# Loading each unit of a weight stream as two transfers of alternate partitions, with at most three of them on order

## The chip, the cores and the metric

The kernel runs on the 8 cores of one Trainium2 chip, all with the same program and no traffic between them. Each core computes 32 of the 256 tokens' results and reads all weights itself. The time is device microseconds of the slowest core. Four cores make a die (0 to 3, 4 to 7). The figures of a profile come from one execution; unless another core is named they are of core 0, the slowest.

## What is computed

One decoder block for 256 tokens of width 1024: a mixer (sparse attention whose keys an indexer picks, beside a retention group) and a feed-forward part that picks 16 of 16384 one-neuron experts per head for 8 heads. Both are modulated by a condition vector `c`. Cut to what matters:

```python
mod = silu(c) @ w_ada + b_ada                       # 6 x 1024: shifts, scales, gates
h = rmsnorm(x, norm_mix_g) * (1 + sc_m) + sh_m
proj = h @ w_in                                     # queries, keys, values, indexer, retention
mixed = concat(dsa_attention(...), retention_group(...)) @ w_out
x = x + gt_m * mixed

h = rmsnorm(x, norm_ffn_g) * (1 + sc_f) + sh_f
qry = h @ w_pq
v1, i1 = top_k(qry_1 @ sub_keys_1, 16); v2, i2 = top_k(qry_2 @ sub_keys_2, 16)
top_s, eid = top_k(v1 + v2, 16)                     # 16 experts per head and token
act = gelu(dot(u_emb[eid], h))
x = x + gt_f * sum(softmax(top_s) * act * v_emb[eid])
return rmsnorm(x, norm_final_g)
```

All arithmetic is in float32, so the weights that one core reads are large: 50 MiB of matrices and then 32 MiB of expert rows.

## The kernel before

**The stream.** The weight matrices lie in HBM as `stream`, 50 units of 128 partitions x 2048 floats, 8 KB per partition and 1 MiB per unit (rows in HBM are 256 bytes apart beyond their 8 KB). `STREAM` (lines 56 to 58) gives the order: the columns of `w_ada` for the mixer, the parts of `w_in` with three further blocks of `w_ada` between them (`modT`), `w_out`, `w_pq`, and the first part of the last gate. In SBUF the units go round a ring of 14 slots (`RING`, `unit(n)`). Each slot has a semaphore, `slot_loaded[s]`.

**Who asks for it.** SyncE's queue does little else than this loop (lines 294 to 302). For unit n it waits until the unit that last held the slot has been used (line 297), then until unit n - 4 has landed (`AHEAD = 4`, line 299), and issues one transfer of all 128 partitions (line 302). Ahead of unit 8 it issues the small table `tab` (line 301). After unit 49 nothing is left to it but a half of the output's store.

**Who uses it.** PE multiplies with most units; its helper `loaded(n)` (lines 746 to 747) waits for the slot's semaphore, and the last product that reads a unit counts up `units_used`. VectorE uses the `modT` units in `row_modulation` (lines 519 to 530): a product with the row `c_row` and a sum, two per unit, counted in `mod_units_used`.

**What follows.** When the first experts of a token row are known (`eid`, line 677), GpSimd orders 32 indirect gathers of 128 rows of 8 KB each (`u_emb` and `v_emb` side by side), lines 319 to 326, into the same ring: gather j takes the slot of unit 50 + j and waits until its former content has been used. Behind them it orders five pieces of the last gate's weights. VectorE takes the dot product with each gathered row (line 725), ScalarE the gelu (line 439), VectorE a weight matrix (line 716), PE the weighted sum (line 1055). A short tail follows the last piece: the gate, the residual sum, the last norm, the store.

**Other transfers.** At the start ScalarE's queue loads `xT` (1 MiB) into `h`, and GpSimd's the small `in_cols`, `rows` and `kiwi`; `keys_in` (1 MiB) comes on ScalarE's queue at 127 us.

Of the kernel before, what the change touches and what calls it, by code (L numbers as in the profile page):

```python
# [23 lines left out]
P = 128  # L24
# [22 lines left out]
UNIT = 2048  # L47
PITCH = UNIT + 64
RING = 14
# [21 lines left out]

TAIL = N_UNITS + N_GATHERS
TAIL_K = KC // 2
AHEAD = 4

EIDS_AT = (0, PTOP // 2, PTOP)

# [15 lines left out]
def build(nc, own_in, xT, stream, gate_whole, gate_halves, keys_in, rows_in, cols_in, kiwi_in, tables, experts, out):  # L93
    with ExitStack() as ctx:
# [3 lines left out]
        def sem(name):  # L98
            return ctx.enter_context(nc.semaphore(name))
# [94 lines left out]
        def unit(n):  # L194
            return ring[n % RING]
# [9 lines left out]
        def used(n):  # L205

            pe, count = USER[n] if n < N_UNITS else (True, PE_UNITS + n - N_UNITS + 1)
            return units_used if pe else mod_units_used, count
# [23 lines left out]
        rows_cleared, rows_loaded, cols_loaded = sem("rows_cleared"), sem("rows_loaded"), sem("cols_loaded")  # L232
        kiwi_loaded, tab_loaded = sem("kiwi_loaded"), sem("tab_loaded")
        keys_loaded = sem("keys_loaded")
        slot_loaded = [sem(f"slot_loaded{s}") for s in range(RING)]
        gathered = [sem(f"gathered{s}") for s in range(RING)]
        tail_loaded = [sem(f"tail_loaded{k}") for k in range(TAIL_K, KC)]
        last_loaded = sem("last_loaded")
# [44 lines left out]
        x2_squares, x2_sums, x2_root = sem("x2_squares"), sem("x2_sums"), sem("x2_root")  # L283
        out_ready, stored = sem("out_ready"), sem("stored")

        def gather_landed(e, j):
            e.wait_ge(gathered[j % RING], 16 * (j // RING + 1))

# [2 lines left out]
        @block.sync  # L291
        def _(sp):
            sp.dma_start(own[:], own_in).then_inc(own_loaded, 16)
            for n in range(N_UNITS):
                if n >= RING:

                    sp.wait_ge(*used(n - RING))
                if n >= AHEAD:
                    sp.wait_ge(slot_loaded[(n - AHEAD) % RING], 16 * ((n - AHEAD) // RING + 1))
                if n == FIRST_UNIT["in", "qi"]:  # L300
                    sp.dma_start(tab[:], tables).then_inc(tab_loaded, 16)
                sp.dma_start(unit(n)[:], stream[n, :, 0:UNIT]).then_inc(slot_loaded[n % RING], 16)  # L302
            sp.wait_ge(out_ready, 1)
            sp.dma_start(out[:, 0:P], wide_junk[:, 0:P]).then_inc(stored, 16)
            sp.wait_ge(stored, 32)
# [141 lines left out]
        def _(e):  # L447
# [71 lines left out]
            def row_modulation(i):  # L519

                for k in range(KC):
                    n = FIRST_UNIT["modT", ROW_MODS[i]] + k // 2
                    if k % 2 == 0:
                        e.wait_ge(slot_loaded[n % RING], 16 * (n // RING + 1))
                    w = unit(n)[:, D * (k % 2):D * (k % 2) + D]
                    last = e.tensor_tensor_reduce(w, w, c_row[:], 1.0, 0.0, ALU.mult, ALU.add, mod_col[:, i, k:k + 1])  # L526
                    if k % 2:
                        last.then_inc(mod_units_used, 1)
                e.wait_ge(*used(n))
                e.tensor_tensor(mod_col[:, i, :], mod_col[:, i, :], in_cols[:, 1 + i, :], ALU.add).then_inc(mod_col_ready, 1)  # L530
# [35 lines left out]
            rotate_query("qi")  # L566
            place_query("qi")
            row_modulation(0)


# [11 lines left out]
            for _ in range(TOPK // 8):  # L582
# [16 lines left out]
                            ALU.mult).then_inc(prob_ready, 1)  # L599

            row_modulation(1)

            e.wait_ge(kT_ready["ka"], TC)
            rotate_keys("kr", RET_H, 64)
            rotate_query("qr")
            row_modulation(2)
            e.wait_ge(inner_ready, 1)
            e.scalar_tensor_tensor(out=inner[:], in0=ps[:, INNER, 0:T], scalar=float(RET_D) ** -0.5, in1=decay[:],
# [111 lines left out]
            for j in range(N_GATHERS):  # L720
                n = N_UNITS + j
                gather_landed(e, j)
                if j:
                    e.wait_ge(dot_ready, j)
                e.tensor_tensor_reduce(u_prod, unit(n)[:, 0:D], h_spread, 1.0, 0.0, ALU.mult, ALU.add,  # L725
                                       dots[:, j:j + 1]).then_inc(dot_ready, 1)
                if j:
                    weigh(j - 1)
# [10 lines left out]
            for i in range(2):  # L739
                half = slice(P * i, P * i + P)  # L740
# [3 lines left out]
        @block.tensor  # L744
        def _(e):
            def loaded(n):
                e.wait_ge(slot_loaded[n % RING], 16 * (n // RING + 1))

            def quarter(g):
                return slice(TO * g, TO * g + TO)  # L750
# [198 lines left out]
            for hd in range(ATT_H):  # L949
                half = slice(ATT_D * (hd % 2), ATT_D * (hd % 2) + ATT_D)  # L950
# [38 lines left out]
            for k in range(KC):  # L989
                n = FIRST_UNIT["out", 0] + k // 2  # L990
# [29 lines left out]
            for q in range(QUADS):  # L1020
                for k in range(KC):
                    n = FIRST_UNIT["pq", q] + k // 2
# [24 lines left out]
            for j in range(N_GATHERS):  # L1047
                n = N_UNITS + j
                if j == N_GATHERS - 1:
                    gate_block(TAIL_K)  # L1050
                gather_landed(e, j)
                e.wait_ge(lhs_ready, j + 1)
                for dq in range(G):
                    first = D + DQ * dq
                    last = e.matmul(ps[quarter(dq), EXPERTS, 0:DQ], lhs[j % LHS_RING][:], unit(n)[:, first:first + DQ],  # L1055
                                    start=(j == 0), stop=(j == N_GATHERS - 1))
                last.then_inc(units_used, 1)
# [102 lines left out]
```

## Time and profile before

| | us |
|---|---|
| median of 3 runs | 285.06 (283.99 to 285.35) |
| the profiled execution, its own time | 286.15 |
| its span, first to last instruction, core 0 | 284.1 |
| spans of all cores | 280.6 to 284.1 |
| busy on core 0: PE, VectorE, ScalarE, GpSimd | 172.8, 137.1, 38.0, 39.4 |
| read from HBM on core 0 | 90.74 MB |

The page divides the span in 40 slices of 7.1 us. In the row of DMA each digit is the busy share of the core's 16 DMA engines in tenths, 9 being 90% or more; the row GB/s is what they moved. A table of stretches gives the same for any window, share and GB/s in its last two columns. A row on a DMA issue gives the median time from issue to landing. PEq, DVEq and SPq are the engines' queues, in which waits and issues stand that are no work of the engine.

### The profile page before, as it was taken

How to read it: one execution, taken by the hardware profiler on the slowest of the kernel's cores; microseconds unless marked ns; L12 is line 12 of the kernel's file. 1: busy time of each engine (PE TensorE's matmuls, PEld its weight loads, DVE VectorE, ACT ScalarE, POOL GpSimd, SP SyncE). 2: the span in 40 equal slices, each digit the busy share in tenths (PEclk: the TensorE clock that was granted, in tenths of full speed). 3: DMA queues.
4: the chain of work that ended last, by engine and by line, in shares of the span. 5: the costliest groups of instructions: out<-in, count | busy, mean ns of one | idle time of the engine just before them, and what ended most of it. 6: DMA issues, size and time to landing. Idle time of an engine off the chain costs nothing.

```text
span 284.1 us, 3446 instructions; the slowest of 8 cores (280.6 to 284.1 us)
## 1 busy us (share of the span) xinstructions
PE 172.8 (61%) x1348; PEld 80.4 (28%) x1348; DVE 137.1 (48%) x357; ACT 38.0 (13%) x94; POOL 39.4 (14%) x47
## 2 busy tenths in 40 slices
PE   0884589995999999967358526407533343333353
PEld 0741146434643464533134203101000000000021
DVE  4141023099953988714030760799544444444533
ACT  2430030000104000132002000221000000000020
POOL 3000000000000000000000276207631453100000
PEclk9995559996899999997758955555555555555557
DMA  6999999999999999999999999999999999999940
GB/s 158 317 319 340 340 334 347 334 341 331 349 341 339 332 344 339 336 340 330 331 345 339 347 323 326 355 336 337 336 337 344 332 345 336 322 332 334 350 183 20
DMA packets 13423, 91.08 MB, mean 321 GB/s; under 512 B 1664, under 2 KB 2064, under 8 KB 2656
## 3 DMA queue, kind: packets, MB, share of 16 engines
q1 hardware_dynamic: 7632, 52.71, 54.9%
q0 software_dynamic: 5344, 36.01, 37.2%
q10 hardware_dynamic: 432, 2.16, 2.6%
q8 instruction: 10, 0.16, 0.2%
q14 instruction: 5, 0.04, 0.0%
HBM read 90.74 MB, written 0.13 MB: 320 GB/s over the span
## 4 chain that ended last, share of the span: by engine, by line
DMA 64%; PE 16%; another core or an unknown queue 7%; DVE 6%; issue 3%; POOL 2%; ACT 1%; SPq 1%; DVEq 0%
DMA ring<-stream 39%; DMA ring<-experts,eid 25%; PE ps L825 5%; PE ps L876 2%; POOL ring L324 2%; PE ps L1027 2%; PE ps L1055 1%; PE ps L1014 1%; PE ps L773 1%; PE ps L833 1%; DVE shared L725 1%; ACT shared L340 1%; SPq L302 1%; PE ps L997 1%
## 5 line engine op out<-in xcount | busy, mean ns | idle before, releaser
L1055 PE MATMUL ps<-ring,lhs 128*32 128x256 f32 x256 | 34.6, 630 | 61.5 <-DVE lhs L716 60.6
L324 POOL DMA_INDIRECT ring<-experts,eid x32 | 34.0, 1062 | 198.0 <-DVE eid L677 158.3
L725 DVE CUSTOM_DVE_ANT_0 shared<-ring,shared 128x1024 f32<-128x1024 f32 x32 | 39.3, 1227 | 40.0 <-DMA ring<-experts,eid 39.8
L825 PE MATMUL ps<-ring,h 128*128 128x512 f32 x128 | 56.2, 595 | 0.0
L1055 PEld LDWEIGHTS ps<-ring,lhs 128*32 128x32 f32 x256 | 7.6, 140 | 88.3 <-issue 88.3
L825 PEld LDWEIGHTS ps<-ring,h 128*128 128x128 f32 x128 | 23.8, 190 | 28.2 <-issue 28.1
L526 DVE CUSTOM_DVE_ANT_0 ring<-ring,c_row 128x1024 f32<-128x1024 f32 x24 | 28.0, 1221 | 3.0 <-DMA ring<-stream 3.0
L767 PE MATMUL ps<-ring,c_col 128*32 128x256 f32 x128 | 12.7, 539 | 8.4 <-DMA ring<-stream 8.4
L439 ACT ACTIVATE gelus<-dots 128x1 f32<-128x1 f32 x32 | 6.5, 203 | 80.6 <-DVE dots L725 80.6
L340 ACT ACTIVATE shared<-ps 128x512 f32<-128x512 f32 (+1 forms) x16 | 7.8, 516 | 70.3 <-PE ps L833 25.2
L1027 PE MATMUL ps<-ring,hfT 128*32 128x256 f32 x128 | 9.9, 453 | 5.1 <-DMA ring<-stream 5.1
L815 PE MATMUL ps<-ring,h 128*32 128x128 f32 x256 | 9.4, 300 | 5.8 <-DMA ring<-stream 5.8
L649 DVE MAX8 val<-shared 128x8 f32<-128x128 f32 x4 | 1.1, 285 | 21.6 <-ACT shared L340 21.6
L815 PEld LDWEIGHTS ps<-ring,h 128*32 128x32 f32 x256 | 7.5, 119 | 7.5 <-DMA ring<-stream 3.9
L716 DVE TENSOR_SCALAR lhs<-same_token,gelus,pick_gate 128x32 f32<-128x32 f32 x32 | 9.5, 298 | 0.1
L997 PE MATMUL ps<-ring,mixT 128*32 128x256 f32 x64 | 6.6, 568 | 4.7 <-DMA ring<-stream 4.7
L773 PE MATMUL ps<-ring,c_col 128*32 128x256 f32 x64 | 8.2, 580 | 2.1 <-issue 2.1
L767 PEld LDWEIGHTS ps<-ring,c_col 128*32 128x32 f32 x128 | 4.4, 140 | 16.1 <-DMA ring<-stream 12.9
L493 DVE TENSOR_TENSOR mix_scale<-ps,in_cols 128x8 f32<-128x8 f32 x1 | 0.2, 167 | 16.7 <-PE ps L833 16.7
L838 PE MATMUL ps<-ident,c_col 128*128 128x128 f32 x16 | 3.8, 429 | 6.7 <-DVE c_col L469 6.7
L1027 PEld LDWEIGHTS ps<-ring,hfT 128*32 128x32 f32 x128 | 4.2, 125 | 10.2 <-DMA ring<-stream 6.9
L480 DVE RECIPROCAL rstd<-rstd 128x256 f32<-128x256 f32 x1 | 1.8, 1753 | 10.0 <-ACT rstd L357 10.0
(210 smaller groups left out, 170.6 us busy)
## 6 DMA issues: line engine op xcount, KB each, us to landing
ring<-stream SPq DMA_DIRECT2D x50, 1024.0 KB, 12.6
ring<-gate_whole POOLq DMA_DIRECT2D x3, 512.0 KB, 35.7
h<-xT ACTq DMA_DIRECT2D x1, 1024.0 KB, 7.4
h<-keys_in ACTq DMA_DIRECT2D x1, 1024.0 KB, 11.9
ring<-experts,eid POOLq DMA_INDIRECT x32, 34.2
ring<-gate_halves POOLq DMA_DIRECT2D x2, 256.0 KB, 35.8
kiwi<-kiwi_in POOLq DMA_DIRECT2D x1, 288.0 KB, 10.8
tab<-tables SPq DMA_DIRECT2D x1, 192.0 KB, 9.9
```

Source lines behind the costliest of these rows:

```text
L324: pool.indirect_dma_start(out=unit(n)[:], out_offset=None, in_=experts, in_offset=bass.IndirectOffsetOnAxis(ap=eid[:, j:j + 1], axis=0)).t ...
L340: e.activation(to, source, ACT.Copy).then_inc(done, 1)
L526: last = e.tensor_tensor_reduce(w, w, c_row[:], 1.0, 0.0, ALU.mult, ALU.add, mod_col[:, i, k:k + 1])
L716: e.tensor_scalar(lhs[j % LHS_RING][:], same_token[:, 0:TO], gelus[:, j:j + 1], gates[:, j:j + 1], ALU.mult, ALU.mult).then_inc(lhs_ready, 1)
L725: e.tensor_tensor_reduce(u_prod, unit(n)[:, 0:D], h_spread, 1.0, 0.0, ALU.mult, ALU.add, dots[:, j:j + 1]).then_inc(dot_ready, 1)
L767: last = e.matmul(ps[quarter(dq), MOD[m], 0:DQ], c_col[:, k:k + 1].to_broadcast([P, TO]), unit(n)[:, first:first + DQ], start=(k == 0), st ...
L773: return e.matmul(ps[quarter(dq), MOD[GT_F], 0:DQ], c_col[:, k:k + 1].to_broadcast([P, TO]), w, **flags)
L815: last = e.matmul(ps[quarter(g), bank, 0:P], own(k), block_w[:, P * g:P * g + P], start=(k == 0), stop=(k == KC - 1))
L825: last = e.matmul(ps[:, banks[c], :], h[:, k, P * c:P * c + P], block_w, start=(k == 0), stop=(k == KC - 1))
L997: last = e.matmul(ps[quarter(dq), MIXED, 0:DQ], mixT[:, k, :], unit(n)[:, first:first + DQ], start=(k == 0), stop=(k == KC - 1))
L1027: last = e.matmul(ps[quarter(g), QRY[q], 0:2 * P], hfT[:, k % 2, TO * (k // 2):TO * (k // 2) + TO], unit(n)[:, first:first + 2 * P], start ...
L1055: last = e.matmul(ps[quarter(dq), EXPERTS, 0:DQ], lhs[j % LHS_RING][:], unit(n)[:, first:first + DQ], start=(j == 0), stop=(j == N_GATHERS ...
```

## The change

A unit is loaded by two transfers. The first takes the even partitions (`unit(n)[0:P:2, :]` from `stream[n, 0:P:2, ...]`), the second the odd ones; each moves 64 rows of 8 KB, 512 KiB. The semaphores per slot give way to two sets of four, `half_loaded[odd][n % 4]`. SyncE now counts on order in halves: ahead of half `PARTS * n + odd` it waits for the half that lies three back (`PARTS_AHEAD = 3`), so three halves, 1.5 MiB, are on order at most, where it was four units, 4 MiB. The wait for the free slot stays ahead of a unit's first half. PE and VectorE wait for both halves of a unit (`unit_landed`). Sizes, places in SBUF, order of units and all arithmetic stay.

```diff
--- before.py
+++ after.py
@@ -71,7 +71,9 @@
 
 TAIL = N_UNITS + N_GATHERS
 TAIL_K = KC // 2
-AHEAD = 4
+PARTS = 2
+PARTS_AHEAD = 3
+UNIT_SEMS = 4
 
 EIDS_AT = (0, PTOP // 2, PTOP)
 
@@ -232,7 +234,7 @@
         rows_cleared, rows_loaded, cols_loaded = sem("rows_cleared"), sem("rows_loaded"), sem("cols_loaded")
         kiwi_loaded, tab_loaded = sem("kiwi_loaded"), sem("tab_loaded")
         keys_loaded = sem("keys_loaded")
-        slot_loaded = [sem(f"slot_loaded{s}") for s in range(RING)]
+        half_loaded = [[sem(f"half{odd}_loaded{s}") for s in range(UNIT_SEMS)] for odd in range(PARTS)]
         gathered = [sem(f"gathered{s}") for s in range(RING)]
         tail_loaded = [sem(f"tail_loaded{k}") for k in range(TAIL_K, KC)]
         last_loaded = sem("last_loaded")
@@ -283,6 +285,13 @@
         x2_squares, x2_sums, x2_root = sem("x2_squares"), sem("x2_sums"), sem("x2_root")
         out_ready, stored = sem("out_ready"), sem("stored")
 
+        def half_landed(e, n, odd):
+            e.wait_ge(half_loaded[odd][n % UNIT_SEMS], 16 * (n // UNIT_SEMS + 1))
+
+        def unit_landed(e, n):
+            for odd in range(PARTS):
+                half_landed(e, n, odd)
+
         def gather_landed(e, j):
             e.wait_ge(gathered[j % RING], 16 * (j // RING + 1))
 
@@ -295,11 +304,14 @@
                 if n >= RING:
 
                     sp.wait_ge(*used(n - RING))
-                if n >= AHEAD:
-                    sp.wait_ge(slot_loaded[(n - AHEAD) % RING], 16 * ((n - AHEAD) // RING + 1))
                 if n == FIRST_UNIT["in", "qi"]:
                     sp.dma_start(tab[:], tables).then_inc(tab_loaded, 16)
-                sp.dma_start(unit(n)[:], stream[n, :, 0:UNIT]).then_inc(slot_loaded[n % RING], 16)
+                for odd in range(PARTS):
+                    before = PARTS * n + odd - PARTS_AHEAD
+                    if before >= 0:
+                        half_landed(sp, before // PARTS, before % PARTS)
+                    sp.dma_start(unit(n)[odd:P:PARTS, :], stream[n, odd:P:PARTS, 0:UNIT]
+                                 ).then_inc(half_loaded[odd][n % UNIT_SEMS], 16)
             sp.wait_ge(out_ready, 1)
             sp.dma_start(out[:, 0:P], wide_junk[:, 0:P]).then_inc(stored, 16)
             sp.wait_ge(stored, 32)
@@ -521,7 +533,7 @@
                 for k in range(KC):
                     n = FIRST_UNIT["modT", ROW_MODS[i]] + k // 2
                     if k % 2 == 0:
-                        e.wait_ge(slot_loaded[n % RING], 16 * (n // RING + 1))
+                        unit_landed(e, n)
                     w = unit(n)[:, D * (k % 2):D * (k % 2) + D]
                     last = e.tensor_tensor_reduce(w, w, c_row[:], 1.0, 0.0, ALU.mult, ALU.add, mod_col[:, i, k:k + 1])
                     if k % 2:
@@ -744,7 +756,7 @@
         @block.tensor
         def _(e):
             def loaded(n):
-                e.wait_ge(slot_loaded[n % RING], 16 * (n // RING + 1))
+                unit_landed(e, n)
 
             def quarter(g):
                 return slice(TO * g, TO * g + TO)
```

SyncE's queue, at the start of the stream. `ring4` is slot 4 of the ring, `slot_loaded0` the semaphore of slot 0. Before:

```order
L302 DMA ring1<-stream 128x2048
L302 DMA ring2<-stream 128x2048
L302 DMA ring3<-stream 128x2048
L302 DMA ring4<-stream 128x2048 [waits slot_loaded0]
L302 DMA ring5<-stream 128x2048 [waits slot_loaded1]
L302 DMA ring6<-stream 128x2048 [waits slot_loaded2]
L302 DMA ring7<-stream 128x2048 [waits slot_loaded3]
L301 DMA tab<-tables 128x384 [waits slot_loaded4]
L302 DMA ring8<-stream 128x2048
```

After, where `half1_loaded0` is the semaphore of the odd half of units 0, 4, 8 and so on:

```order
L313 DMA ring0<-stream 64x2048 x2
L313 DMA ring1<-stream 64x2048
L313 DMA ring1<-stream 64x2048 [waits half0_loaded0]
L313 DMA ring2<-stream 64x2048 [waits half1_loaded0]
L313 DMA ring2<-stream 64x2048 [waits half0_loaded1]
L313 DMA ring3<-stream 64x2048 [waits half1_loaded1]
...
L313 DMA ring6<-stream 64x2048 [waits half0_loaded1]
L313 DMA ring7<-stream 64x2048 [waits half1_loaded1]
L313 DMA ring7<-stream 64x2048 [waits half0_loaded2]
L308 DMA tab<-tables 128x384
L313 DMA ring8<-stream 64x2048 [waits half1_loaded2]
L313 DMA ring8<-stream 64x2048 [waits half0_loaded3]
```

Each unit's issue has become two, and each of them waits for the half three places earlier; `tab` still stands between units 7 and 8, but the wait for a landing that stood with it has gone to the issue behind it.

VectorE, at the first `modT` block (units 12 to 15, `row_modulation`), before:

```order
L526 ISA ring12,mod_col<-ring12,c_row 128x1024 [waits slot_loaded12]
...
L526 ISA ring12,mod_col<-ring12,c_row 128x1024
...
L526 ISA ring13,mod_col<-ring13,c_row 128x1024 [waits slot_loaded13]
...
L526 ISA ring13,mod_col<-ring13,c_row 128x1024
...
L526 ISA ring0,mod_col<-ring0,c_row 128x1024 [waits slot_loaded0]
...
L530 TENSOR_TENSOR mod_col<-mod_col,in_cols 128x8 [waits mod_units_used]
```

And after:

```order
L538 ISA ring12,mod_col<-ring12,c_row 128x1024 [waits half1_loaded0,half0_loaded0]
...
L538 ISA ring12,mod_col<-ring12,c_row 128x1024
...
L538 ISA ring13,mod_col<-ring13,c_row 128x1024 [waits half1_loaded1,half0_loaded1]
...
L538 ISA ring13,mod_col<-ring13,c_row 128x1024
...
L538 ISA ring0,mod_col<-ring0,c_row 128x1024 [waits half1_loaded2,half0_loaded2]
...
L542 TENSOR_TENSOR mod_col<-mod_col,in_cols 128x8 [waits mod_units_used]
```

The work and its order are the same; the wait ahead of each unit is for two semaphores. PE's products stand just so, with the same two waits where one was.

## Rows read from the trace of the kernel before

**Rows 1.** The page, core 0: DMA share and rate in 40 slices, packets
```profile
DMA  6999999999999999999999999999999999999940
GB/s 158 317 319 340 340 334 347 334 341 331 349 341 339 332 344 339 336 340 330 331 345 339 347 323 326 355 336 337 336 337 344 332 345 336 322 332 334 350 183 20
DMA packets 13423, 91.08 MB, mean 321 GB/s; under 512 B 1664, under 2 KB 2064, under 8 KB 2656
```

**Rows 2.** Long stretches of core 0: engines' busy us, clock, DMA share, GB/s
```profile
core 0: us, PE busy (x) PEld busy (x) DVE busy (x) ACT busy (x) POOL busy (x), PEclk, DMA share, GB/s
...
30.00:150.00 120.00, 100.60 (x710) 52.94 (x710) 61.63 (x151) 15.37 (x35) 0.00 (x0) 0.86 1.00 338
180.00:265.00 85.00, 30.27 (x229) 6.43 (x224) 49.38 (x118) 8.30 (x35) 24.42 (x24) 0.50 0.99 337
```

**Rows 3.** The page: the chain that ended last, by engine
```profile
DMA 64%; PE 16%; another core or an unknown queue 7%; DVE 6%; issue 3%; POOL 2%; ACT 1%; SPq 1%; DVEq 0%
```

**Rows 4.** Who waited for whom: us in total, times, longest
```profile
PE ps L767 <- DMA ring<-stream: 8.4, 6, 3.9
...
DVE shared L725 <- DMA ring<-experts,eid: 39.8, 23, 2.8
```

**Rows 5.** The tail of core 0: start, duration, engine, line, operation
```profile
276.99 2.09 PE L773 MATMUL ps<-ring,c_col 128*32 128x256 f32 x24
...
281.91 0.35 SPq L304 DMA_DIRECT2D out<-wide_junk  x1
```

**Rows 6.** SyncE's own waits: us in total, times, longest
```profile
SPq L299 <- DMA ring<-stream: 100.7, 36, 5.9
...
SPq L302 <- PE ps L825: 0.2, 1, 0.2
```

**Rows 7.** The page: DMA issues, KB each, median us to landing
```profile
ring<-stream SPq DMA_DIRECT2D x50, 1024.0 KB, 12.6
out<-wide_junk SPq DMA_DIRECT2D x1, 64.0 KB, 1.6
```

**Rows 8.** Line 302: duration in ns (least, median, most), first and last start
```profile
L302 SPq DMA_DIRECT2D ring<-stream x50: 327/328/1482, 1.2 to 158.5; - x50
```

**Rows 9.** The DMA queues from 282 to 284.1 us, the store of the output
```profile
DMA packets 288, 0.13 MB, mean 62 GB/s; under 512 B 32, under 2 KB 288, under 8 KB 288
...
q1 hardware_dynamic: 144, 0.07, 11.2%
```

**Rows 10.** Short stretches of core 0, columns as in group 2
```profile
4.00:6.00 2.00, 0.00 (x0) 0.00 (x0) 1.64 (x7) 0.42 (x2) 0.00 (x0) 1.00 0.79 180
...
268.00:270.00 2.00, 1.08 (x8) 0.23 (x8) 0.89 (x2) 0.09 (x1) 0.00 (x0) 0.50 0.98 348
270.00:272.00 2.00, 1.08 (x8) 0.23 (x8) 0.62 (x3) 0.20 (x1) 0.00 (x0) 0.50 0.91 320
272.00:274.00 2.00, 0.00 (x0) 0.00 (x0) 1.14 (x1) 0.00 (x0) 0.00 (x0) 0.50 0.60 231
274.00:276.00 2.00, 1.54 (x16) 0.91 (x20) 0.61 (x4) 1.49 (x2) 0.00 (x0) 0.50 0.18 74
276.00:278.00 2.00, 2.00 (x24) 1.06 (x20) 0.43 (x1) 0.00 (x0) 0.00 (x0) 0.50 0.05 18
270.00:278.00 8.00, 4.62 (x44) 2.20 (x48) 2.80 (x8) 1.69 (x3) 0.00 (x0) 0.50 0.44 161
```

**Rows 11.** The last stretch on core 4, columns as in group 2
```profile
core 4: us, PE busy (x) PEld busy (x) DVE busy (x) ACT busy (x) POOL busy (x), PEclk, DMA share, GB/s
270.00:278.00 8.00, 5.27 (x50) 2.71 (x50) 2.71 (x10) 1.75 (x3) 0.00 (x0) 0.69 0.31 117
```

**Rows 12.** Span and granted TensorE clock of three cores
```profile
core 0: 284.1 us, clock 0.713
...
core 4: 280.6 us, clock 0.728
...
core 7: 282.9 us, clock 0.726
```

## The prediction

> **What bounds the kernel now.** I read the slices of the page first. The DMA row stands at 9 from the second slice to the thirty-eighth, and the rate in it hardly moves [rows 1]. Two long stretches say the same: from 30 to 150 us, where the weight stream runs nearly alone, the DMA share is 1.00 at 338 GB/s, and from 180 to 265 us, where the expert gathers run, 0.99 at 337 GB/s [rows 2]. The chain of waits agrees: 64% of it is DMA [rows 3]. PE waits for stream units (8.4 us at the modulations) and DVE for gathered rows (39.8 us), both because bytes come no faster [rows 4]. So the kernel is 91.08 MB at some 338 GB/s, a head of a few us and a tail behind the last bytes: the last gate products start at 276.99, the store is issued at 281.91, and the change touches neither [rows 5]. What only reorders compute is worth nothing; what counts is the rate, a gap in the transfers, or the moment of the last byte.
>
> The change is in SyncE's queue. There the waits for landed units are 100.7 us at line 299 alone, those for a free ring slot 0.2 us [rows 6]. So the limit of four units on order decides when a unit is asked for, never the ring, and that stays so. A unit lands a median 12.6 us after its issue [rows 7]: four units of 3.1 us each (1.049 MB at 338 GB/s). It stands in line; the DMA engines never wait for it.
>
> **The change part by part.**
>
> Issues. 50 become 100. Each takes SyncE 0.33 us, the last of before is at 158.5 us [rows 8], so 33 us of 157, and SyncE has nothing else there: covered, cost nothing. The cover would go if an issue took over 1.55 us, what half a unit takes to move. The queue behind a waiting SyncE holds only the stream, `tab` and the last store. `tab` loses the landing it waited for and goes out right behind unit 7, an us or two earlier; its reader is PE's small product for the rotation rows, deep under the bound: 0.
>
> Waits at the users. PE and DVE wait for two semaphores in place of one, on units for which they idle anyway [rows 4]: 0. No user works on a half, since each needs all 128 partitions, so an early first half gives nothing either.
>
> Packets. The rows keep their 8 KB; 50 more transfers bring 16 completion packets each, 800 in all. The nearest price is the store at the end: 144 packets, 128 of them of 512 bytes, filled 11.2% of 16 engines over 2.1 us, so 0.112 x 16 x 2.1 / 144 = 26 ns each [rows 9]. 800 x 26 ns / 16 = 1.3 us is the upper end, nothing the lower. A completion packet is far smaller than the priced one: I take **+0.5 us**.
>
> What is on order. Before, when a unit lands, 3 units (9.3 us of work) are still on order. After, when a half lands, it is 2 halves (1.05 MB, 3.1 us). In that time SyncE must see the landing, issue, and the first bytes must flow. The trace prices this on idle engines alone: the store of 64 KB takes 1.6 us from issue to landing, its bytes included [rows 7]. That leaves a margin of 1.5 us, if all 16 engines are level. They aren't: after 270 us the shares of the 2 us stretches on core 0 are 0.91, 0.60, 0.18 and 0.05 [rows 10], that is 0.44 x 8 = 3.5 us of work for the mean engine and some 7.5 for the last. The mean engine is 4 us ahead of the last there; on core 4 the work after 270 us is only 0.31 x 8 = 2.5 us [rows 11]. An engine that is ahead by more than the margin runs dry until the last has landed its part. A gap of that kind stands at 4 to 6 us, where the first transfer runs out and the stream takes over: share 0.79, 0.4 us lost [rows 10]. Lower end nothing (the engines in front idle, the last one does not), upper end five per cent of the 150 us of stream, 7.5 us, which is one such gap at every fifth of the 97 halves that wait. Idle engines give some of it back: from 272 to 274 us, at a share of 0.60, 231 GB/s moved, 385 per full share against 338, so 14% more speed for 40% idle, a third. I take **+0.5 us**, near the lower end, because the engine that ends last is the one without the gap.
>
> Level engines. The same throttle holds the front engines back and leaves the last more of the bandwidth. If all ended together, the 8 us x 161 GB/s = 1.29 MB that core 0 moved after 270 us [rows 10] would take 3.8 us at 338 GB/s and end at 273.8 instead of about 277.5: 3.7 us is the upper end. The lower end is nothing, since behind the stream come 100 us of gathers without such a limit, in which the engines may drift apart again. With the same bytes core 0 takes 284.1 us, core 7 282.9 and core 4 280.6 [rows 12], and the kernel's time is the slowest's. I take what brings core 0 down to core 7, **-1.2 us**.
>
> The pattern. The rows go to other engines than before and are read with another step. The gathers are a trial of that: 128 rows at random places, at 337 GB/s against 338 [rows 2]. So the order of rows doesn't seem to matter: 0. The ends are 348 GB/s, which 268 to 270 us reached [rows 10], 3% of 150 us or -4.4 us, and a loss of the same kind of 5%, +7.5.
>
> The sum on the profiled execution: 284.1 + 0.5 + 0.5 - 1.2 = 283.9 of span. Its own time was 286.15, 2.05 around the span, so 285.95, and it ran 1.09 above the median of 285.06. **Forecast 284.9 us**, no difference that could be told, as 0.5% (1.4 us) is about what a measurement of this kernel can tell from none.
>
> Two rules of the Trainium skill bear on this. "DMA: Bandwidth & Descriptors" (Rules for kernel authors) says of two transfers to disjoint partition halves that one shouldn't bother, as both spray over the same 16 engines. By it the change has no gain at all, the -1.2 us falls away and the time is 286.1; the trace of before has no transfer of 64 partitions that could say. The same page (Anatomy of one DMA) puts the fixed cost of a DMA at about 2.0 us, where the store here took 1.6 with its bytes; by the page's figure the margin is 1.1 us and not 1.5, and the sum would stay.
>
> **The rivals.**
>
> Starved engines (slower). The wait for halves takes the place of the queue: if landing to first bytes on busy engines comes near 3.1 us, or the spread inside each half is above the 1.5 us of margin, all engines stand still a little in every round. For it: the 4 us of core 0. Against it: those ahead idle first, and that speeds up the rest. At a share of 0.95 over 150 us it is +7.5, less a quarter given back, on a kernel without the other gains 285.06 + 5.6 = 290.7 us. It decides from a share of 0.98 down (+2 us). Chance 0.24.
>
> A worse pattern (slower). The share stays 1.00 at fewer GB/s, as engines get in each other's way: +7.5 us, 292.5. Only the gathers speak, against it. 0.05.
>
> Levelling that lasts (faster). The spread at the end halves or better on every core: -3 us in place of -1.2, 283.0 us. For it: cores 0 and 4 differ so much that the spread looks like something a core keeps. Against it: the 100 us of gathers. 0.22.
>
> Faster packets (faster). Fewer requests in line, or the pattern, lift the rate to 348 GB/s: -4.4 us, 280.6 us. 0.11.
>
> Nothing of its kind happens, bytes over rate is all: 285.1 to 286.1, inside the forecast's case.
>
> **How the numbers follow.** The forecast's case (283.6 to 286.5) has 0.38; faster 0.22 + 0.11 = 0.33; slower 0.24 + 0.05 = 0.29. The likeliest case ends at 283.6 and 286.5; the range runs from 281.6 to 290.8 us. It takes in the levelling and all of the starved case up to its price; left out are most of the faster packets and the upper part of the slower cases, together 2 in 10.
>
> **What would show it.** Right: from 30 to 150 us a share of 0.98 or more at 335 to 341 GB/s; halves that land about 4.7 us after issue (three of 1.55); on core 0 the shares behind 270 us fall off more steeply, and it is no longer 1.2 us behind core 7. Starved engines: that share under 0.98 and more GB/s per share. A worse pattern: share 1.00 and fewer GB/s. Lasting levelling: the shares of 274 to 278 us near nothing on core 0. Faster packets: over 342 GB/s at full share. The forecast is wrong if the rate from 30 to 150 us moves by over 1% either way.

## The result, and the profile after

The changed kernel takes **316.07 us** (median of 6 runs, 313.93 to 316.97) where the kernel before, run beside it on the same chip, takes 284.87 us (6 runs, 283.99 to 285.75). The ratio is 1.108, with a 95% interval of 1.105 to 1.111: 31 us slower. The forecast was 284.9 us with a range from 281.6 to 290.8. It was wrong, and the price of its starved rival (290.7 us) was far too small as well. In experiment 4 one of the five runs, the profiled one, fell in a slower state of cores 0 to 3, so its time below is the median of the other four and its landing time that of core 5.

The page of the changed kernel, on its slowest core, core 2: the DMA share and the rate in 40 slices, the packets, the chain, and the DMA issues with their median time to landing.

```profile
DMA  7989897999898899899987899999999999999980
GB/s 208 284 259 283 278 294 220 290 291 272 250 310 260 275 291 280 280 272 287 302 266 282 279 290 279 323 323 353 336 337 344 338 339 345 339 339 320 332 324 29
DMA packets 14225, 91.11 MB, mean 290 GB/s; under 512 B 2464, under 2 KB 2864, under 8 KB 3456
...
DMA 79%; another core or an unknown queue 7%; DVE 5%; PE 4%; issue 2%; POOL 2%; ACT 1%; SPq 0%; DVEq 0%
DMA ring<-stream 56%; DMA ring<-experts,eid 23%; POOL ring L336 2%; PE ps L1067 1%; DVE shared L737 1%; PE ps L785 1%; ACT shared L352 1%; PE ps L1052 1%; PE ps L1039 0%; PE ps L845 0%; DVE shared L665 0%; DVE idx L667 0%; DVE idx L662 0%; DVE shared L687 0%
...
ring<-stream SPq DMA_DIRECT2D x100, 512.0 KB, 5.7
```

Against [rows 1], the first 25 slices have fallen from some 338 to some 280 GB/s; from the twenty-eighth on, where the gathers run and no limit holds them, the rate is the old one. The bytes are the same. DMA's part of the chain has grown from 64% [rows 3] to 79%. The same in long stretches (columns as in [rows 2]):

```profile
core 2: us, PE busy (x) PEld busy (x) DVE busy (x) ACT busy (x) POOL busy (x), PEclk, DMA share, GB/s
0.00:10.00 10.00, 3.05 (x14) 3.08 (x15) 3.91 (x18) 2.00 (x3) 2.71 (x10) 1.00 0.76 226
10.00:30.00 20.00, 12.70 (x132) 7.12 (x130) 4.04 (x2) 5.81 (x8) 0.00 (x0) 0.86 0.92 276
30.00:150.00 120.00, 103.19 (x613) 52.74 (x617) 57.53 (x137) 13.40 (x28) 0.00 (x0) 0.76 0.90 277
150.00:180.00 30.00, 17.72 (x169) 8.99 (x161) 4.18 (x15) 3.03 (x9) 0.00 (x0) 0.63 0.86 279
180.00:200.00 20.00, 9.05 (x85) 3.60 (x82) 10.10 (x46) 1.15 (x3) 9.65 (x11) 0.52 0.93 290
200.00:300.00 100.00, 37.91 (x294) 9.65 (x290) 52.33 (x126) 10.60 (x39) 28.17 (x27) 0.51 0.99 337
300.00:314.10 14.10, 5.75 (x58) 2.71 (x58) 5.24 (x15) 1.95 (x4) 0.00 (x0) 0.62 0.44 158
```

From 30 to 150 us the share is 0.90 at 277 GB/s, where it was 1.00 at 338 [rows 2]. With that the whole difference can be added up: a stretch loses its length times (338 - rate) / 338. For before the same stretches are these:

```profile
core 0: us, PE busy (x) PEld busy (x) DVE busy (x) ACT busy (x) POOL busy (x), PEclk, DMA share, GB/s
0.00:10.00 10.00, 3.27 (x15) 3.30 (x16) 3.91 (x18) 2.00 (x3) 2.71 (x10) 1.00 0.75 200
10.00:30.00 20.00, 12.90 (x135) 6.89 (x133) 4.04 (x2) 5.81 (x8) 0.00 (x0) 0.81 0.99 330
...
150.00:180.00 30.00, 18.08 (x206) 7.80 (x204) 10.96 (x51) 4.33 (x9) 12.30 (x13) 0.67 1.00 337
180.00:200.00 20.00, 7.15 (x57) 1.52 (x56) 19.24 (x56) 4.04 (x14) 6.73 (x6) 0.50 0.99 341
...
270.00:284.10 14.10, 6.08 (x58) 2.84 (x58) 4.86 (x15) 1.95 (x4) 0.00 (x0) 0.62 0.28 101
```

| stretch | lost before | lost after | difference |
|---|---|---|---|
| 0 to 10 us | 4.1 | 3.3 | -0.8 |
| 10 to 30 us | 0.5 | 3.7 | +3.2 |
| 30 to 150 us | 0.0 | 21.7 | +21.7 |
| 150 to 180 us | 0.1 | 5.2 | +5.1 |
| 180 to 200 us | -0.2 | 2.8 | +3.0 |
| the rest up to the last 14.1 us | 0.4 | 0.3 | -0.1 |
| the last 14.1 us | 9.9 | 7.5 | -2.4 |

The sum is +29.7 us, and the spans differ by 30.0 (314.1 against 284.1). So 33 us were lost while halves of units were waited for, and some 3 came back at the two ends. As both kernels move the same bytes, such a sum closes whatever the cause: it says where the time went, not why.

SyncE's own waits (us in total, times, longest) and its issues (ns least, median, most, first and last start; the last line is the time to landing) say who held the transfers back. Line 289 is the helper `half_landed`:

```profile
SPq L313 <- DMA ring<-stream: 96.1, 61, 5.9
SPq L289 <- DMA ring<-stream: 50.7, 35, 3.7
...
SPq L313 <- DVE mod_col L538: 0.5, 1, 0.5
SPq L313 <- PE ps L837: 0.3, 1, 0.3
```

```profile
L313 SPq DMA_DIRECT2D ring<-stream x100: 471/472/738, 1.2 to 202.2; - x100
...
DMA to landing us min/median/max: 4.3/5.7/12.5
```

SyncE waits for landings of the stream for 147 us; the ring (a unit not yet used by DVE or PE) holds it back for 0.8 us. The last half goes out at 202.2 us, where the last unit went out at 158.5 [rows 8]. A half lands 5.7 us after its issue. Three halves are 1.573 MB, and 1.573 MB every 5.7 us is 276 GB/s, where the window from 30 to 150 us shows 277: the rate is **what is on order divided by the round trip**. That much is arithmetic for any queue that is kept at its limit; what counts is that the round trip stays this long. At 338 GB/s the three halves are moved in 4.65 us, a whole microsecond before the first of them is reported as landed and replaced.

### The profile page after: what moved, and what is told of

The parts are those of the page before. It is cut to its first block, busy times and chain, and to the rows that moved or that the text cites. A ratio compares the mean times of both kernels' runs of the same rounds, so it can differ in the third digit from the quotient of the medians.

```text
span 314.1 us, 3539 instructions; the slowest of 8 cores (306.0 to 314.1 us)
## 1 busy us (share of the span) xinstructions
PE 189.4 (60%) x1348; PEld 87.9 (28%) x1348; DVE 137.3 (44%) x357; ACT 37.9 (12%) x94; POOL 40.5 (13%) x47
## 4 chain that ended last, share of the span: by engine, by line
DMA 79%; another core or an unknown queue 7%; DVE 5%; PE 4%; issue 2%; POOL 2%; ACT 1%; SPq 0%; DVEq 0%
DMA ring<-stream 56%; DMA ring<-experts,eid 23%; POOL ring L336 2%; PE ps L1067 1%; DVE shared L737 1%; PE ps L785 1%; ACT shared L352 1%; PE ps L1052 1%; PE ps L1039 0%; PE ps L845 0%; DVE shared L665 0%; DVE idx L667 0%; DVE idx L662 0%; DVE shared L687 0%
## 5 line engine op out<-in xcount | busy, mean ns | idle before, releaser
L837 PE MATMUL ps<-ring,h 128*128 128x512 f32 x128 | 67.6, 693 | 1.5 <-DMA ring<-stream 1.5
L336 POOL DMA_INDIRECT ring<-experts,eid x32 | 35.1, 1097 | 228.9 <-DVE eid L689 183.9
L837 PEld LDWEIGHTS ps<-ring,h 128*128 128x128 f32 x128 | 27.5, 219 | 36.5 <-issue 36.0
L779 PE MATMUL ps<-ring,c_col 128*32 128x256 f32 x128 | 12.7, 538 | 10.8 <-DMA ring<-stream 10.8
L1039 PE MATMUL ps<-ring,hfT 128*32 128x256 f32 x128 | 12.4, 537 | 10.8 <-DMA ring<-stream 10.8
L352 ACT ACTIVATE shared<-ps 128x512 f32<-128x512 f32 (+1 forms) x16 | 7.8, 516 | 85.6 <-PE ps L845 33.1
L827 PE MATMUL ps<-ring,h 128*32 128x128 f32 x256 | 10.7, 327 | 9.1 <-DMA ring<-stream 9.1
L827 PEld LDWEIGHTS ps<-ring,h 128*32 128x32 f32 x256 | 8.7, 130 | 11.2 <-issue 11.1
L785 PE MATMUL ps<-ring,c_col 128*32 128x256 f32 x64 | 6.8, 556 | 6.6 <-DMA ring<-stream 6.6
L522 DVE TENSOR_TENSOR shared<-ps,tab 128x512 f32<-128x512 f32 (+1 forms) x6 | 3.3, 557 | 9.1 <-PE ps L896 4.9
```

The costliest lines, as they stand in the source:

```text
L336: pool.indirect_dma_start(out=unit(n)[:], out_offset=None, in_=experts, in_offset=bass.IndirectOffsetOnAxis(ap=eid[:, j:j + 1], axis=0)).t ...
L352: e.activation(to, source, ACT.Copy).then_inc(done, 1)
L779: last = e.matmul(ps[quarter(dq), MOD[m], 0:DQ], c_col[:, k:k + 1].to_broadcast([P, TO]), unit(n)[:, first:first + DQ], start=(k == 0), st ...
L785: return e.matmul(ps[quarter(dq), MOD[GT_F], 0:DQ], c_col[:, k:k + 1].to_broadcast([P, TO]), w, **flags)
L827: last = e.matmul(ps[quarter(g), bank, 0:P], own(k), block_w[:, P * g:P * g + P], start=(k == 0), stop=(k == KC - 1))
L837: last = e.matmul(ps[:, banks[c], :], h[:, k, P * c:P * c + P], block_w, start=(k == 0), stop=(k == KC - 1))
```

## The experiments

The two theories at first: the halves are too few (three of 0.5 MB on order in place of four of 1 MB), or their pattern is bad (64 alternate partitions). Beside them the kernel before took 284.58 us (runs 1 to 4), 284.30 (5 to 8) and 284.35 (9 to 12), and the ratios are to these.

**1. The same halves, eight on order.** The diff is against the changed kernel.

```diff
-PARTS_AHEAD = 3
-UNIT_SEMS = 4
+PARTS_AHEAD = 8
+UNIT_SEMS = 8
```

> The changed kernel (two transfers of 64 alternate partitions per unit) with eight halves on order instead of three, that is 4 MiB as before the change. Depth theory (three halves are too few, the engines run dry): the loss of 31.2 us goes nearly whole, 285 to 288 us, DMA share 0.98 or more from 30 to 150 us at 335 GB/s or more. Pattern theory (64 alternate partitions make the packets themselves slower, 308 GB/s per full share in the stream of the changed kernel against 338 before): the share comes back to 1.00 but at 305 to 312 GB/s, which over 52 MB costs some 15 us: 298 to 302 us. If both count, the time lies near 300 and the remainder of 316 is depth.

Measured: 284.08 us, ratio 0.999 (0.997 to 1.001). The row of 30 to 150 us, on its slowest core:

```profile
30.00:150.00 120.00, 99.70 (x730) 53.85 (x726) 61.54 (x151) 16.36 (x37) 0.00 (x0) 0.89 1.00 340
```

All 31 us are back with the pattern, the 100 issues and the 800 added packets left in. The pattern is cleared, and so are issues and packets.

**2. Whole units as before, two on order.** Against before:

```diff
-AHEAD = 4
+AHEAD = 2
```

> The kernel before with whole units of 128 partitions, two on order instead of four. When a unit lands, 1 MiB is still on order, just what the changed kernel has when a half lands; the pattern is that of before. Depth theory: share near 0.90 and 300 GB/s or less in the stream, 300 to 316 us. Pattern theory: share 0.97 or more, 285 to 290 us.

Measured: 302.40 us, ratio 1.065 (1.060 to 1.069).

```profile
30.00:150.00 120.00, 97.45 (x666) 51.91 (x666) 59.29 (x144) 14.73 (x33) 0.00 (x0) 0.84 0.94 299
```

```profile
ring<-stream SPq DMA_DIRECT2D x50, 1024.0 KB, 7.0
```

The old pattern loses as well once little is on order: 2.097 MB in 7.0 us are 300 GB/s, and the window shows 299, of which 9 are `keys_in`.

**3. Halves of neighbouring partitions, eight on order.** Against the changed kernel with eight on order:

```diff
-                    sp.dma_start(unit(n)[odd:P:PARTS, :], stream[n, odd:P:PARTS, 0:UNIT]
+                    sp.dma_start(unit(n)[P // 2 * odd:P // 2 * odd + P // 2, :], stream[n, P // 2 * odd:P // 2 * odd + P // 2, 0:UNIT]
```

> Two transfers per unit of 64 partitions that lie together (0 to 63, 64 to 127), eight on order. If half units as such cost, this is as slow as the alternate halves at eight. If it is where the rows land or come from, it differs: by the ports that the Trainium skill's page SBUF describes, 64 neighbouring partitions reach half of the ports, so the stream would fall well under 300 GB/s unless the two halves in flight fill each other's gap, 300 us or far more; by a theory in which alternation itself does harm it is near 285 us.

Measured: 359.98 us, ratio 1.267 (1.263 to 1.270), the worst of the halves.

```profile
30.00:150.00 120.00, 79.64 (x488) 41.69 (x483) 45.86 (x114) 9.55 (x21) 0.00 (x0) 0.76 1.02 223
```

The share is full and the rate 223 GB/s: this is what a worse pattern looks like, and the changed kernel looks different (0.90 at 277). Such a pattern exists, but the changed kernel doesn't have it.

**4. Halves by columns (all 128 partitions, rows of 4 KB), three on order.** Against the changed kernel:

```diff
-                    sp.dma_start(unit(n)[odd:P:PARTS, :], stream[n, odd:P:PARTS, 0:UNIT]
+                    sp.dma_start(unit(n)[:, UNIT // 2 * odd:UNIT // 2 * odd + UNIT // 2], stream[n, :, UNIT // 2 * odd:UNIT // 2 * odd + UNIT // 2]
```

> Two transfers per unit, each of all 128 partitions but half the columns (rows of 4 KB), three on order: the same bytes per transfer and on order as the changed kernel, with the partitions of before. Depth theory: as slow as the changed kernel, 308 to 320 us with a share near 0.90. Pattern theory: 285 to 292 us.

Measured: 316.9 us, ratio 1.114 (1.107 to 1.121), a half landing 5.5 us after its issue (5.5 to 5.8 on the cores of the changed kernel). Another shape with the same bytes on order loses the same: what is on order decides, not which rows are in a half. The issue takes 0.33 us here and 0.47 in the changed kernel, so its length isn't the cause either.

**5. The same halves, four on order.** Against the changed kernel:

```diff
-PARTS_AHEAD = 3
-UNIT_SEMS = 4
+PARTS_AHEAD = 4
+UNIT_SEMS = 8
```

> The changed kernel with four halves on order instead of three (2 MiB). The runs with three halves, two whole units and three column halves all fit one round trip: a transfer lands 4.0 us plus its own moving time (its bytes at 338 GB/s) after its issue, and so the rate is bytes on order over that. Round-trip theory: 2.10 MB / (4.0 + 1.55 us) = 378 GB/s is above the 338 that the memory gives, so most of the loss is gone, 285 to 292 us, the rest from rounds that take longer. A theory in which each landing costs a fixed gap of 0.35 us whatever is on order would leave it at 316. A theory of spread between engines alone (a margin of 1.6 us more) gives 288 to 295.

Measured: 288.33 us, ratio 1.016 (1.011 to 1.020).

```profile
30.00:150.00 120.00, 98.37 (x707) 52.55 (x699) 61.55 (x151) 15.31 (x35) 0.00 (x0) 0.87 0.99 329
```

```profile
L313 SPq DMA_DIRECT2D ring<-stream x100: 471/472/1312, 1.2 to 167.1; - x100
...
DMA to landing us min/median/max: 5.4/6.4/12.6
```

One half more gives back 28 of the 31 us. It has the same 2.097 MB on order as experiment 2 and is 14 us faster, so bytes alone aren't the rule: a smaller transfer comes back sooner (6.4 against 7.0 us) and is replaced sooner.

**6. Quarters (every fourth partition, 256 KB), five on order.** Against the changed kernel:

```diff
-PARTS = 2
-PARTS_AHEAD = 3
-UNIT_SEMS = 4
+PARTS = 4
+PARTS_AHEAD = 5
+UNIT_SEMS = 3
```

> Each unit by four transfers of 32 partitions, each fourth one, and five of them on order (1.25 MiB; when one lands, 1 MiB is left, as in the changed kernel). Round-trip theory: 1.311 MB / (4.0 + 0.78 us) = 274 GB/s against 277 in the changed kernel, so as slow as that, 314 to 322 us. Fixed gap for each landing (0.32 to 0.37 us in the two runs so far): 200 landings, 285 + 65 = 350 us. Theory that what is left at a landing decides (1 MiB in all three): between 302 and 316.

Measured: 320.40 us, ratio 1.125 (1.120 to 1.130).

```profile
30.00:150.00 120.00, 87.14 (x535) 45.03 (x535) 55.68 (x132) 11.38 (x25) 0.00 (x0) 0.84 0.95 271
```

```profile
L313 SPq DMA_DIRECT2D ring<-stream x200: 468/469/2004, 1.2 to 211.2; - x100
...
DMA to landing us min/median/max: 3.5/5.0/9.8
```

Had every landing cost a gap of its own, 200 of them would have cost twice what 100 do. They don't; 1.311 MB in a round trip of 5.0 us are 262 GB/s. The window shows 271, and within it the median landing is 4.8 us, which gives 273.

**7. Whole units, three on order.** Against before:

```diff
-AHEAD = 4
+AHEAD = 3
```

> The kernel before with three whole units on order instead of four. Round-trip theory: 3.15 MB / (4.0 + 3.1 us) = 443 GB/s, far above 338: 284 to 286 us, no difference. If there is something to gain by keeping the engines level (the step of the prediction worth -1.2 us), it shows here without the starvation: 283 us.

Measured: 283.93 us, ratio 0.9995 (0.998 to 1.001).

```profile
30.00:150.00 120.00, 108.17 (x706) 56.16 (x698) 61.35 (x151) 15.42 (x35) 0.00 (x0) 0.79 1.00 339
```

Three units on order are enough, and a tighter limit that is still enough gains nothing that could be told.

**8. Where the row step counts: neighbouring rows in memory, alternate partitions in SBUF, eight on order.** Against the changed kernel with eight on order; the rows lie in memory in another order, so that each partition gets the same data as ever.

```diff
-                    sp.dma_start(unit(n)[odd:P:PARTS, :], stream[n, odd:P:PARTS, 0:UNIT]
+                    sp.dma_start(unit(n)[odd:P:PARTS, :], stream[n, P // 2 * odd:P // 2 * odd + P // 2, 0:UNIT]
...
+        w = np.concatenate([w[:, 0:P:2], w[:, 1:P:2]], axis=1)
```

> Halves, eight on order, alternate partitions in SBUF but 64 neighbouring rows in memory (the rows of a unit are laid out evens first, odds behind, so the result is the same). Eight halves of neighbouring rows on neighbouring partitions took 360 us, of alternate rows on alternate partitions 284. If it is where the rows land (the ports of the Trainium skill's page SBUF), this is fast, 284 to 287 us; if it is where they come from, it is slow, 350 us or more.

Measured: 284.46 us, ratio 1.000 (0.998 to 1.002).

**9. Quarters, eight on order.** As experiment 6, with `PARTS_AHEAD = 8` and `UNIT_SEMS = 4`.

> Each unit by four transfers of 32 partitions, eight of them on order: 2 MiB, the same bytes on order as two whole units (302.4 us) and four halves (288.3 us). Round-trip theory: a transfer that is a quarter as large returns its permission to order sooner, 2.097 MB / (4.0 + 0.78 us) = 439 GB/s against 295 for the two whole units and 378 for the four halves, so no loss is left: 284 to 287 us. Theory that only the bytes on order decide: between 288 and 302. Theory of a cost per transfer (200 of them): above 288.

Measured: 286.39 us, ratio 1.007 (1.003 to 1.011).

```profile
30.00:150.00 120.00, 98.32 (x708) 51.87 (x709) 61.53 (x151) 15.37 (x35) 0.00 (x0) 0.88 1.00 331
```

A third kernel with 2.097 MB on order, and the fastest of the three: 302.4 us with two transfers, 288.3 with four, 286.4 with eight. Some 2 us are still missing.

**10. Whole units, one on order.** Against before:

```diff
-AHEAD = 4
+AHEAD = 1
```

> The kernel before with a single unit on order: a unit is asked for when the one before has landed, so the time from landing to the first bytes lies open in the trace. Round-trip theory with the 4.0 us as found with full queues: 1.049 MB / 7.1 us = 148 GB/s, 50 units x 7.1 = 355 us for the stream and about 470 us in all. If the 4.0 us are made of standing in the memory's line and of engines that are not level, both fall away here: the 1.6 us that the store takes give 1.049 MB / (1.6 + 2.5 us) = 256 GB/s and about 330 us.

Measured: 378.21 us, ratio 1.329 (1.321 to 1.336), a unit landing 4.9 us after its issue. That is between the two times that were expected. One round of it in steps of half a microsecond, where a unit was issued at 60.72 us (start, duration of the group, engine, line):

```profile
60.72 15.04 SPq L302 DMA_DIRECT2D ring<-stream  x4
```

```profile
60.50:61.00 0.50, 0.50 (x22) 0.28 (x18) 0.47 (x3) 0.00 (x0) 0.00 (x0) 1.00 0.00 0
61.00:61.50 0.50, 0.50 (x28) 0.50 (x22) 0.47 (x3) 0.00 (x0) 0.00 (x0) 1.00 0.00 0
61.50:62.00 0.50, 0.50 (x21) 0.21 (x12) 0.22 (x2) 0.00 (x0) 0.00 (x0) 1.00 0.92 147
...
63.50:64.00 0.50, 0.00 (x0) 0.00 (x0) 0.00 (x0) 0.00 (x0) 0.00 (x0) 1.00 1.05 426
64.00:64.50 0.50, 0.00 (x0) 0.00 (x0) 0.00 (x0) 0.00 (x0) 0.00 (x0) 0.56 0.98 410
...
65.00:65.50 0.50, 0.00 (x0) 0.00 (x0) 0.00 (x0) 0.00 (x0) 0.00 (x0) 0.50 0.05 16
65.50:66.00 0.50, 0.29 (x1) 0.29 (x2) 0.00 (x0) 0.00 (x0) 0.00 (x0) 0.50 0.00 0
```

The DMA engines stand at 0.00 until 61.5, at least 0.8 us after the issue, move the unit by 65.0 or so, and stand at 0.00 again before the next begins. With an empty line a unit lands in 4.9 us, so 1.8 us beyond the 3.1 that it takes to move at 338 GB/s. At the 410 to 426 GB/s that this round reaches it would move in 2.5 us, and 2.4 us would be left.

**11. The other half of experiment 8: alternate rows in memory, neighbouring partitions in SBUF, eight on order.**

```diff
-                    sp.dma_start(unit(n)[odd:P:PARTS, :], stream[n, odd:P:PARTS, 0:UNIT]
+                    sp.dma_start(unit(n)[P // 2 * odd:P // 2 * odd + P // 2, :], stream[n, odd:P:PARTS, 0:UNIT]
...
+        w = np.stack([w[:, 0:P // 2], w[:, P // 2:P]], axis=2).reshape(w.shape)
```

> The fourth corner: eight halves on order, neighbouring partitions in SBUF (0 to 63, 64 to 127), alternate rows in memory. If where the rows land decides, it is as slow as the neighbouring halves, 355 to 362 us, at a DMA share near 1.00 and 223 GB/s; otherwise 284.

Measured: 359.02 us, ratio 1.260 (1.255 to 1.266).

```profile
30.00:150.00 120.00, 83.51 (x493) 43.52 (x486) 45.95 (x114) 9.54 (x21) 0.00 (x0) 0.75 1.02 228
```

With eight halves on order, then: alternate partitions 284.1 and 284.5 us with either order in memory, neighbouring partitions 360.0 and 359.0. Only where the rows land in SBUF matters, not where they come from.

**12. Whole units, fourteen on order, so that only the ring's slots limit them.** Against before:

```diff
-AHEAD = 4
+AHEAD = 14
```

> The kernel before with the limit at fourteen, the ring's own size, so that only free slots hold SyncE back. Round-trip theory: no difference (284 to 286 us), the rate is the memory's. If a limit is worth something by keeping the engines level, this is slower by an us or more.

Measured: 284.39 us, ratio 0.999 (0.996 to 1.003).

```profile
L302 SPq DMA_DIRECT2D ring<-stream x50: 328/2138/10831, 1.2 to 137.4; - x50
...
DMA to landing us min/median/max: 12.0/33.1/37.4
```

A unit now lands after 33 us instead of 12.6 [rows 7], and the time is the same. Not all fourteen are on order at once: 33.1 us at 3.1 us each are some 11 units, and the issue itself now waits, a median of 2.1 us.

**The law behind these times.** The time from issue to landing is the larger of two: 4.1 us plus what the transfer itself takes to move, or all bytes on order at 338 GB/s. The 4.1 is fitted to the first three rows.

| kernel | on order, MB | itself, us | 4.1 + itself | on order / 338 GB/s | landing measured | on order / landing, GB/s | window, GB/s | time, us |
|---|---|---|---|---|---|---|---|---|
| the change, 3 halves | 1.573 | 1.55 | 5.65 | 4.65 | 5.7 | 276 | 277 | 316.1 |
| 2 units | 2.097 | 3.10 | 7.2 | 6.2 | 7.0 | 300 | 299 | 302.4 |
| 5 quarters | 1.311 | 0.78 | 4.9 | 3.9 | 5.0 | 262 | 271 | 320.4 |
| 4 halves | 2.097 | 1.55 | 5.65 | 6.2 | 6.4 | 328 | 329 | 288.3 |
| 8 quarters | 2.097 | 0.78 | 4.9 | 6.2 | 6.3 | 333 | 331 | 286.4 |
| 3 units | 3.146 | 3.10 | 7.2 | 9.3 | 9.5 | 331 | 339 | 283.9 |
| before, 4 units | 4.194 | 3.10 | 7.2 | 12.4 | 12.6 | 333 | 338 | 284.9 |
| 1 unit | 1.049 | 3.10 | 7.2 | 3.1 | 4.9 | 214 | 208 | 378.2 |

How well is it tried? From 4.0 us, which the changed kernel and experiments 2 and 4 had given, 5 quarters were expected at 274 GB/s and 314 to 322 us before they ran; 271 and 320.4 were measured. In the three fitted rows, though, what is on order is the transfer itself and 1.05 MB more each time, so "on order / 338 and 1.0 us more" fits them as well. 4 halves and 8 quarters rule that out: it gives 7.2 us for both, and 6.4 and 6.3 were measured. In the rows where on order / 338 is the larger, the law says no more than that the bytes go at full rate. Outside the fitted rows only one unit depends on the 4.1, and there the law fails: the line is empty at every issue, and the 4.1 us are 1.8. So the 4.1 holds for two to five transfers on order in this kernel; what it is made of is open.

The windows of before, of 2 and 3 units, of 4 halves and of 8 quarters hold `keys_in` too, 9 GB/s of their rate; without it the stream runs up to 4% below on order / landing. Where the two columns of the law are near each other (4 halves) a per cent or two is still lost. Late landings, which a median hides, would do that; no run separates them.

## Why the prediction was wrong, point by point

**The bound** was read rightly. The kernel is bytes over rate: DMA has 79% of the chain, and with the rate restored (experiment 1) the time is back.

**Issues.** An issue takes 0.47 us and not the assumed 0.33, so 47 us of 202. It is covered all the same, as eight halves at 284.08 us show. **`tab`** and **the waits at the users** were put at 0, and nothing in that run contradicts it. **Packets**: put at +0.5 us. The same run holds all 800 more packets at a ratio of 0.999 (0.997 to 1.001), so they cost at most 0.4 us or so, unless something else gained as much.

**What is on order: the step that failed.** It was put at +0.5 us with 7.5 us as the upper end; it measured **+33 us** (3.2 + 21.7 + 5.1 + 3.0). The mechanism was named; the size of its main term was wrong, and with it everything that followed. The prediction took 1.6 us, from the store on idle engines [rows 7], for landing, issue and first bytes, and got a margin of 1.5 us. The right figure was 4.1 us: 4.1 + 1.55 us of round trip against 4.65 us of work on order. There is no margin but a lack of 1.0 us. The round trip is shared by three halves, so each of the 97 halves that wait comes 1.0 / 3 us late: 32 us, and 33 were counted. A store on idle engines couldn't show this, and no row of before could size it, since its queue was always full. But the page of before had a warning that was left unused:

```profile
own<-own_in SPq DMA_DIRECT2D x1, 10.5 KB, 3.5
```

`own` is SyncE's first transfer, issued at 0.75 us with the first units of the stream right behind it. It took 3.5 us for 10.5 KB (2.8 to 4.3 on the eight cores), where two halves cover 3.1 us. With that row in place of the store the margin is gone. An upper end made from one gap [rows 10] at every fifth half was a guess at how often. If the round trip is too long, it is so each time. Then nothing but the round trip sets the rate, and the loss grows with the whole length of the stream.

The prediction named a figure at which it tips (3.1 us for landing to first bytes), which 4.1 us is beyond, and gave it 0.24 on the ground that idle engines make the rest faster. That ground fell too. 277 GB/s at a share of 0.90 are 308 per full share, less than the 338 of before and not more (308 to 332 on the eight cores); two units give 299 / 0.94 = 318. So the idle tenth was not partly made up for: the rate fell by 18% where the share fell by 10%. "More GB/s per share" was listed as the mark of starved engines, and it isn't one. The other marks came out plainly as that rival's: the share under 0.98, and halves that land after 5.7 us and not 4.7.

Of the fixed time of a transfer the prediction named the Trainium skill's figure of 2.0 us, which its section (Anatomy of one DMA) fits to transfers issued from GpSimd. The same page of the Trainium skill, "DMA: Bandwidth & Descriptors" (Latency and other measured facts), puts an access to HBM at 0.2 us on average and 2 us at high load, and says that a lighter load makes the fixed cost smaller. The runs agree in kind: 1.8 us with an empty line, 4.1 us with a line in use. Which part of those 2.3 us is memory and which is the line of other packets no run here tells apart.

**Level engines.** Put at -1.2 us. In the changed kernel the last stretch is indeed 2.4 us shorter than before's. But the runs in which the stream isn't starved don't turn a limit into time: 3 and 14 units on order and eight halves give 283.9, 284.4 and 284.1 us, each with a ratio to before's four units between 0.999 and 1.000. The term is 0 as a gain to be had; whether the changed kernel's steeper end comes from the limit stays open, since cores of one run differ as much [rows 10 to 12].

**The pattern.** Put at 0 with ends of -4.4 and +7.5, and 0 it is, shown by experiments 1 and 8. The reason given (random rows of the gathers are as fast) was about memory only, and held for that. On the side of SBUF a half may cost a third of the rate, far outside the ends: 223 and 228 GB/s with neighbouring partitions. The Trainium skill's rule "don't bother", cited ahead, is borne out for what this change does: with enough on order two halves are neither better nor worse than one unit (284.08 against 284.58 us), and not the 286.1 that the sum without its gain gave. For neighbouring halves the measured loss is far more than no gain, 27%.

**The rivals.** Starved engines happened, at 31 us and not 5.6. Had the law above been known, 0.524 x 3 / 5.65 = 278 GB/s over the 52.4 MB of stream gives 188 us against 155, so +33. The worse pattern, the lasting levelling and the faster packets did not happen.

## What to carry to other kernels

When a change limits how many transfers are on order, compare the bytes on order with the rate times the whole round trip of one transfer, and take the round trip from a transfer on a busy line: here 4.1 us plus its own moving time. In the runs 2.1 MB were too little with transfers of 1 MB (6% lost) and 3.1 MB enough; with 512 or 256 KB, 2.1 MB still lost 1.6 and 0.7%, and 4.2 MB of 512 KB lost nothing. A wait in a queue that is always full is slack that can be thrown away for nothing up to that point and costs in full beyond it, on every transfer; from 3 units on order up, no limit and no lack of one changed the time here. If a tile is to be cut by partitions, cut it so that each part is spread over all of SBUF, as alternate partitions are.

## What the runs showed of the hardware that was not expected

- **The time beyond its own moving that a transfer needs to land is about twice as long when the line is in use**: 1.8 us with one unit on order (2.4 by the rate of its own round), 4.1 us with two units, three halves or five quarters.
- **Halves of 64 neighbouring partitions run at 223 to 228 GB/s with all DMA engines at a share of 1.02** on the slowest cores (223 to 243 on all), alternate ones at 340, and the order in memory is of no account. The Trainium skill has a reason: by "SBUF — State Buffer" (Door 1: The DMA port swizzle) partitions 0 to 63 reach only half of the 16 ports on the DMA's side and 64 to 127 the other half, for some 218 GB/s each. By the same section alternate partitions touch all the ports. The rates measured with neighbouring ones are 2 to 11% above its figure. Eight halves on order hold four of either side, and yet they don't fill each other's gap; no run here shows why.
- **Starved DMA engines are slower per share, not faster**: 308 and 318 GB/s per full share in the starved streams (285 with five quarters), against 338. With one unit on order it turns round: 208 / 0.59 = 353, and within a round 410 to 426 GB/s at a share near 1, but 147 GB/s at 0.92 in the half microsecond in which the unit begins. So a busy share alone does not give a rate, and 338 is not the most that a core's engines can move; all eight cores run at once here, and what shares the rest was not tried.
- **The issue of 64 partitions takes SyncE 0.47 us, alternate or neighbouring, that of 128 partitions 0.33**, also with half the columns; quarters take 0.47 as well. With fourteen units on order the issue itself waits: a median of 2.1 and up to 10.8 us.
